# Expert weights of a mixture of experts: down weights in 2 MB loads of 16 KB per partition, in six double slots

## The edit

The down weights are viewed with four rows of an expert in each partition (512 rows a load, 16 KB per partition), and each load fills a double slot, like the gate/up loads. So a pair has four down loads of 2 MB instead of eight of 1 MB. The down products go through half of the rows of both experts (4 MB) at a time, and wait for both loads of that half before its first product. `last_use` says which count of `chunk_used` frees a double slot. The activation is transposed in the matching order of rows.

```diff
-        up_landed = [sem(f"up_landed{n}") for n in range(RING // 2)]
-        down_landed = [None] * 4 + [sem(f"down_landed{n}") for n in range(4, RING)]
+        pair_slot_landed = [sem(f"pair_slot_landed{n}") for n in range(RING // 2)]
...
+        def last_use(n):
+
+            if n < 2 * UP_CHUNKS:
+                return n + 1
+            at = n - 2 * UP_CHUNKS
+            return 2 * UP_CHUNKS + at // 4 * 4 + 2 + at // 2 % 2
...
-        down_v = w_down[0].rearrange("e (c p k) n -> e c p (k n)", k=2, p=P)
+        down_v = w_down[0].rearrange("e (c p k) n -> e c p (k n)", k=4, p=P)
...
             def ring_down(experts, n):
-                e, c = experts[n % 2], (n - 2 * UP_CHUNKS) // 2
-                src = down_v[bass.ds(e, 1), c].rearrange("e p n -> p (e n)")
-                sp_.dma_start(ring[:, slot_of(n), :], src).then_inc(down_landed[slot_of(n)], 16)
+                slot, at = slot_of(n), n - 2 * UP_CHUNKS
+                src = down_v[bass.ds(experts[at // 2 % 2], 1), at // 4].rearrange("e p n -> p (e n)")
+                sp_.dma_start(ring[:, slot:slot + 2, :].rearrange("p a n -> p (a n)"), src)\
+                    .then_inc(pair_slot_landed[slot // 2], 16)
...
                 for n in range(start, 2 * UP_CHUNKS, 2):
-                    used(sp_, p - 1, n + 1 + RING) if n < RING else used(sp_, p, n + 1 - RING)
+                    used(sp_, p - 1, last_use(n + RING)) if n < RING else used(sp_, p, last_use(n - RING))
                     ring_up(experts, n)
-                for n in range(2 * UP_CHUNKS, PAIR_CHUNKS):
-                    used(sp_, p, n - RING)
+                for n in range(2 * UP_CHUNKS, PAIR_CHUNKS, 2):
+                    used(sp_, p, last_use(n - RING))
                     ring_down(experts, n)
...
-                for c in range(DOWN_CHUNKS):
-                    chunk = 2 * UP_CHUNKS + 2 * c
-                    pair_landed(pe, p, chunk)
-                    pair_landed(pe, p, chunk + 1)
-                    for kk in range(2):
-                        f = 2 * c + kk
+                for c in range(DOWN_CHUNKS // 2):
+                    for b in range(2):
+                        pair_landed(pe, p, 2 * UP_CHUNKS + 4 * c + 2 * b)
+                    for kk in range(4):
+                        f = 4 * c + kk
                         for n in range(2):
                             for b in range(2):
-                                at = kk * D + n * BANK
+                                at = kk % 2 * D + n * BANK
+                                chunk = 2 * UP_CHUNKS + 4 * c + 2 * b + kk // 2
...
-                                if kk == 1 and n == 1:
+                                if kk % 2 == 1 and n == 1:
                                     last.then_inc(chunk_used, 1)
```

More of the change, by code:

```diff
@@ L278, in weights, with slot_fills @@
             return ring[:, slot_of(n), :] if at is None else extra[at]
-        def up_fills(p, n):
+        def slot_fills(p, n):
             slot = slot_of(n) // 2
-            if slot < 2:
-                return 1 if first(p) else p * 2 + (-1 if n < RING else 0) + 1
-            return p if slot < 4 and not first(p) else p + 1
+            skipped = (slot < 2 and not (first(p) and n < RING)) or (2 <= slot < 4 and not first(p))
+            return p * 2 + (1 + (n >= RING) - skipped)
         def pair_landed(pe, p, n):
[L290 to L297, removed]
+            at = extra_of(p, n)
+            if at is not None:
+                pe.wait_ge(extra_landed[at // 2], 16 * (p + 1))
+            else:
+                pe.wait_ge(pair_slot_landed[slot_of(n) // 2], slot_fills(p, n) * 16)
+        def last_use(n):
[3 more added lines that the diff above has]
+            return 2 * UP_CHUNKS + at // 4 * 4 + 2 + at // 2 % 2
         def used(eng, p, n):
@@ L366, in ring_up @@
                 slot = slot_of(n)
-                up_pair(experts, n, ring[:, slot:slot + 2, :].rearrange("p a n -> p (a n)"), up_landed[slot // 2])
+                up_pair(experts, n, ring[:, slot:slot + 2, :].rearrange("p a n -> p (a n)"),
+                        pair_slot_landed[slot // 2])
             def ring_down(experts, n):
-                e, c = experts[n % 2], (n - 2 * UP_CHUNKS) // 2
-                src = down_v[bass.ds(e, 1), c].rearrange("e p n -> p (e n)")
-                sp_.dma_start(ring[:, slot_of(n), :], src).then_inc(down_landed[slot_of(n)], 16)
+                slot, at = slot_of(n), n - 2 * UP_CHUNKS
+                src = down_v[bass.ds(experts[at // 2 % 2], 1), at // 4].rearrange("e p n -> p (e n)")
+                sp_.dma_start(ring[:, slot:slot + 2, :].rearrange("p a n -> p (a n)"), src)\
+                    .then_inc(pair_slot_landed[slot // 2], 16)
             sp_.wait_ge(lru_split, 1)
@@ L390, in _ @@
                 ring_up((2, 3), n)
-            for n in range(2 * UP_CHUNKS, PAIR_CHUNKS):
-                used(sp_, 0, n - RING)
+            for n in range(2 * UP_CHUNKS, PAIR_CHUNKS, 2):
+                used(sp_, 0, n + 1 - RING)
                 ring_down((0, 1), n)
@@ L1136, in gate_up @@
                     chunk = UP_CHUNKS * b + k
-                    pair_landed(pe, p, chunk)
+                    if k % 2 == 0:
+                        pair_landed(pe, p, chunk)
                     for n in range(2):
@@ L1155, in turn_act @@
                 pe.wait_ge(act_made, p * 2 + b + 1)
-                turns = act_sb[:, b, :].rearrange("s (c p k) -> s c k p", k=2, p=P)
+                turns = act_sb[:, b, :].rearrange("s (p k) -> s k p", k=4)
                 for j in range(4):
-                    last = pe.transpose(pair_ps[0][:, j * P:(j + 1) * P], turns[:, j // 2, j % 2, :], ident[:, :])
+                    last = pe.transpose(pair_ps[0][:, j * P:(j + 1) * P], turns[:, j, :], ident[:, :])
                 last.then_inc(act_turned, 1)
@@ L1185, in experts @@
                 pe.wait_ge(put_made, p + 1)
-                for c in range(DOWN_CHUNKS):
-                    chunk = 2 * UP_CHUNKS + 2 * c
-                    pair_landed(pe, p, chunk)
-                    pair_landed(pe, p, chunk + 1)
-                    for kk in range(2):
-                        f = 2 * c + kk
+                for c in range(DOWN_CHUNKS // 2):
[3 more added lines that the diff above has]
+                        f = 4 * c + kk
                         for n in range(2):
                             for b in range(2):
-                                at = kk * D + n * BANK
+                                at = kk % 2 * D + n * BANK
+                                chunk = 2 * UP_CHUNKS + 4 * c + 2 * b + kk // 2
                                 last = pe.matmul(pair_ps[0][SLOTS * b:SLOTS * (b + 1), n * BANK:(n + 1) * BANK],
                                                  actT[:, b, f % 4, SLOTS * (f // 4):SLOTS * (f // 4 + 1)],
-                                                 weights(p, chunk + b)[:, at:at + BANK], start=(f == 0), stop=(f == 7),
+                                                 weights(p, chunk)[:, at:at + BANK], start=(f == 0), stop=(f == 7),
                                                  skip_group_check=True)
-                                if kk == 1 and n == 1:
+                                if kk % 2 == 1 and n == 1:
                                     last.then_inc(chunk_used, 1)
```

## The computation

```python
def expert_block(args):                       # for each of 32 experts, its tokens (top 4 of 32)
    xb, e = args
    gu = xb @ w_gate_up[e] + b_gate_up[e]     # [1024, 2048] float32: 8 MB an expert
    g_ = jnp.minimum(gu[..., ::2], SWIGLU_LIMIT)
    u_ = jnp.clip(gu[..., 1::2], -SWIGLU_LIMIT, SWIGLU_LIMIT)
    act = (u_ + 1.0) * (g_ * jax.nn.sigmoid(SWIGLU_ALPHA * g_))
    return act @ w_down[e] + b_down[e]        # [1024, 1024] float32: 4 MB an expert
...
out = jax.ops.segment_sum(yrows * row_gate, row_tok, ...)[:t]
```

## Where the time went without the edit

| what | value |
|---|---|
| median of 3 runs | 1343.31 us (1342.94 to 1343.6) |
| the profiled execution | 1343.19 us |
| its span in the profile | 1341.3 us |
| TensorE matmuls | 1197.7 us busy, 89% |
| gate/up products, L1141 | 1984 matmuls, 445.8 us; idle before them 36.7 us, 35.9 us of it for gate/up loads |
| down products, L1195 | 1024 matmuls, 223.3 us; idle before them 13.6 us, for ScalarE |
| gate/up loads into the ring | 124 of 2048 KB, 22.6 us from issue to landing |
| down loads | 128 of 1024 KB, 24.8 us |

### One profiled run, no edit

How to read it: one execution, slowest core, us unless ns; L and a number is a source line. 1 busy time by engine, 2 the same in 40 slices (tenths; PEclk the granted TensorE clock), 3 DMA queues, 4 the chain that set the end, 5 groups by cost and what they waited for, 6 DMA issues and landing times.

```text
span 1341.3 us, 15598 instructions
## 1 busy us (share of the span) xinstructions
PE 1197.7 (89%) x6158; PEld 651.2 (49%) x6158; DVE 396.8 (30%) x728; ACT 243.7 (18%) x371; POOL 237.3 (18%) x127
## 2 busy tenths in 40 slices
PE   5978779898989999999999898888989888898987
PEld 5878768677864443434434242333424243242423
DVE  2847997642441221111211110121111012111102
ACT  3567344345430000000000000000000000000001
POOL 6648665677430000000000000000000000000000
PEclk8989899999989998999999999999999999999999
DMA  7434433334597999999999999999999999999995
GB/s 220 139 118 126 135 117 126 126 128 156 225 375 288 394 425 415 426 424 428 424 429 425 428 424 426 428 423 430 424 429 424 426 428 424 428 425 428 425 426 238
DMA packets 78035, 454.48 MB, mean 339 GB/s; under 512 B 6704, under 2 KB 35568, under 8 KB 45232
## 3 DMA queue, kind: packets, MB, share of 16 engines
q1 hardware_dynamic: 75568, 451.00, 82.5%
q0 software_dynamic: 688, 1.86, 0.6%
q10 hardware_dynamic: 1744, 1.14, 0.3%
HBM read 452.92 MB, written 1.05 MB: 338 GB/s over the span
## 4 chain that ended last, share of the span: by engine, by line
PE 51%; DMA 21%; issue 13%; POOL 10%; DVE 3%; ACT 1%; SPq 0%; POOLq 0%; DVEq 0%
DMA ring<-in_w_gate_up_dram 21%; PE misc L1141 19%; PE misc L1195 17%; POOL w_lo L486 9%; PE misc L1113 5%; PE wide L864 2%; PE wide L842 2%; PE wide L1120 1%; PE wide L871 1%; PE misc L1129 1%; DVE scratch L1614 1%; DVE scratch L1630 1%; ACT scratch L779 1%; PE misc L1158 1%; DMA ring<-in_w_in_dram 0%
## 5 line engine op out<-in xcount | busy, mean ns | idle before, releaser
L1141 PE MATMUL misc<-ring,scratch 128*64 128x512 f32 x1984 | 445.8, 598 | 36.7 <-DMA ring<-in_w_gate_up_dram 35.9
L1141 PEld LDWEIGHTS misc<-ring,scratch 128*64 128x64 f32 x1984 | 134.7, 137 | 330.6 <-issue 252.4
L486 POOL TENSOR_TENSOR w_lo<-ring,w_hi 128x1024 fp32r<-128x1024 f32 x88 | 223.6, 2560 | 135.7 <-ACT w_hi L577 135.4
L1195 PE MATMUL misc<-ring,scratch 128*64 128x512 f32 x1024 | 223.3, 593 | 13.6 <-ACT scratch L779 13.6
L1613 DVE TENSOR_SCALAR scratch<-misc 128x512 f32<-128x512 f32 x32 | 22.1, 692 | 519.6 <-PE misc L1141 519.6
L1195 PEld LDWEIGHTS misc<-ring,scratch 128*64 128x64 f32 x1024 | 84.6, 137 | 141.3 <-issue 139.5
L577 ACT ACTIVATE w_hi<-ring 128x1024 fp32r<-128x1024 f32 x88 | 92.2, 1055 | 107.4 <-PE wide L842 55.5
L842 PE MATMUL wide<-aT_hi,w_hi 128*128 128x256 f32 x384 | 82.4, 298 | 17.9 <-ACT w_hi L577 15.5
L842 PE MATMUL wide<-aT_lo,w_hi 128*128 128x256 f32 x384 | 81.2, 295 | 0.0
L1113 PE MATMUL misc<-scratch,xn 128*128 128x128 f32 x544 | 70.5, 290 | 11.3 <-DVE scratch L1614 9.0
L1113 PEld LDWEIGHTS misc<-scratch,xn 128*128 128x128 f32 x544 | 67.3, 201 | 15.1 <-issue 13.6
(11 more groups left out here) (278 smaller groups left out, 972.7 us busy)
## 6 DMA issues: line engine op xcount, KB each, us to landing
ring<-in_w_gate_up_dram SPq DMA_DIRECT2D x124, 2048.0 KB, 22.6
ring<-in_w_down_dram SPq DMA_DIRECT2D x128, 1024.0 KB, 24.8
ring<-in_w_in_dram SPq DMA_DIRECT2D x20, 1024.0 KB, 5.4
ring<-in_w_kv_dram SPq DMA_DIRECT2D x8, 1024.0 KB, 5.1
ring<-in_w_out_dram SPq DMA_DIRECT2D x8, 1024.0 KB, 5.0
ring<-in_w_q_dram SPq DMA_DIRECT2D x4, 1024.0 KB, 5.0
ring<-in_w_o_dram SPq DMA_DIRECT2D x4, 1024.0 KB, 5.0
xbc<-in_w_gate_up_dram SPq DMA_DIRECT2D x2, 2048.0 KB, 12.2
```

The source lines that it names most:

```text
L486: pool.tensor_tensor(w_lo[:, n % UNITS, :, :], slot_view(slot)[:, KH * half:KH * (half + 1), :], w_hi[:, n % UNITS, :, :], ALU.subtract).t ...
L1141: last = pe.matmul(ps[SLOTS * half:SLOTS * (half + 1), n * BANK:(n + 1) * BANK], xsel[:, k, SLOTS * b:SLOTS * (b + 1)], weights(p, chunk)[ ...
L1195: last = pe.matmul(pair_ps[0][SLOTS * b:SLOTS * (b + 1), n * BANK:(n + 1) * BANK], actT[:, b, f % 4, SLOTS * (f // 4):SLOTS * (f // 4 + 1) ...
```

## Expected

The prediction took the weight stream, not TensorE, to bound the expert stage. Its terms were 1343.3 + 2.4 (ramp) + 2.1 (end) = 1347.8, shaded to 1347.3 us because fewer loads may save a trifle; range 1342.0 to 1350.5.

## Measured

The edit hardly moved the run time (+0.14%).

| | before | after |
|---|---|---|
| median of 20 runs each | 1342.95 us | 1344.6 us |
| ratio after to before | | 1.0014, 95% interval 1.0008 to 1.002 |
| span of the profiled execution | 1341.3 us | 1342.6 us |
| steady period of a pair of experts | 59.04 us | 58.76 us |

The kernel became 1.65 us slower: little, but clear of noise.

A forecast was written before the change was run, and what follows sets the result against it.

The forecast's parts named there:

- The bound: Expert stage: bound by the weight stream, not TensorE; a pair of experts still costs 59.1 us at 426 GB/s.
- The ramp: First pair: next load waits for all down products, 3.4 us more idle stream, 1.0 us regained at 520 us: +2.4 us.
- The end: Last pair: second half of the down products waits for the last down weights, 1326.0 instead of 1323.9: +2.1 us.
- larger packets and fewer down loads should buy nothing visible: Weight stream: same bytes at 426 GB/s with 8 KB or 16 KB packets, so no gain; fewer loads perhaps a trifle.
- strongest way to the other side: Whole weight stream: 8 KB packets really cost the share of 1.02 against 1.00; 6.3 us comes back, for 1341.5 us.

## Review

### Why the prediction was right, and where its sum was not

The forecast was 1347.3 us, 4.0 us slower than before, in a range from 1342.0 to 1350.5 us. The kernel took 1344.6 us: slower, as forecast, but by 1.65 us. The chance of 0.60 stood on slower by over 0.2%; what came, a change within 0.2%, had 0.26. The range of 8.5 us was wide against such an effect, and that the time lies in it owes something to that width: one term of the sum was wrong.

**The bound was right.** The prediction said that the stream of weights sets the pace of the experts and that a pair stays at about 59.1 us. It went from 59.04 to 58.76 us, with the DMA share at 1.01 in both kernels. Neither the wait for 4 MB nor the later release shows in the steady state: put into the kernel before one at a time, they left a pair at 59.04 and 59.07 us.

**The ramp was right, but not whole.** It said that the slots freed late in the first pair leave the stream idle 3.4 us longer, with 1.0 us won back soon after, +2.4 us. The kernel after shows 167 GB/s from 450 to 460 us where there were 324, and 424 at 520 us where there were 383: 3.7 less 1.0, +2.7 us. It missed a second short stretch: from 560 to 570 us the stream moved 383 GB/s where there were 431, 1.1 us more (2.5 us with the late release alone). With the late release alone, the kernel before took 1345.72 us instead of 1343.68, +2.0 us.

**The end was right in kind.** It said that the second half of the last down products would wait for the last landing, +2.1 us. With that wait alone the kernel before took 1345.37 us, +1.7 us. In the kernel after TensorE stood idle for 2.39 us there, and then the 32 matmuls took 8.78 us where the 32 before them took 7.09, at a mean granted clock of 0.80, so partly at 2.4 GHz and partly at 1.2. The forecast had no term for the clock:

```profile
1313.88 7.09 PE L1200 MATMUL misc<-ring,scratch 128*64 128x512 f32 x32 [0.69 <-ACT scratch L783]
1323.36 8.78 PE L1200 MATMUL misc<-ring,scratch 128*64 128x512 f32 x32 [2.39 <-DMA ring<-in_w_down_dram]
```

```profile
1323.40:1332.10 8.70, 8.70 (x32) 3.06 (x32) 0.00 (x0) 0.00 (x0) 0.00 (x0) 0.80 0.01 2
```

**The step that failed: "larger packets and fewer down loads should buy nothing visible".** It was read from two windows of the kernel before, one mostly of 8 KB packets and one mostly of 16 KB, both 426 GB/s, and only 0.5 us were allowed for fewer loads. The two together took 0.28 us off each pair, 0.25 us of it the longer packets: an estimated 3.5 to 3.9 us over some 14 pairs. With everything as in the change but 8 KB runs inside the 2 MB loads, the kernel took 1348.76 us (ratio 1.0035 to before, against 1.0014 for the change), and a pair 59.01 us instead of 58.76. The number of loads, cut in both of these, made 0.03 us at most. The windows hid part of it since they were cut at the time when TensorE started on the last gate/up load, about 2 us after that stretch of the stream had ended; so each mixed both kinds of packet. Cut 1.7 us earlier they differ by 2 GB/s, some 0.1 us in 19.7, still less than the period shows:

```profile
891.40:911.10 19.70, 17.87 (x102) 9.43 (x100) 5.18 (x11) 1.99 (x4) 0.00 (x0) 1.00 1.02 425
911.10:950.40 39.30, 35.27 (x152) 11.59 (x149) 4.01 (x9) 1.23 (x2) 0.00 (x0) 1.00 1.00 427
```

The prediction named the gain as its strongest way to the other side, by the DMA share of 1.02 against 1.00 in the same windows, and priced it at 6.3 us; 3.5 to 3.9 us came. It was neither nothing nor large enough to pay for the rest.

The Trainium skill, in "DMA: Bandwidth & Descriptors", section "Why small descriptors are slow (HBM only)", tells of a small fixed overhead per packet and of its weight at 256 bytes. The trace agrees in kind and shows it at 8 KB: 512 fewer packets a pair, 32 on each of 16 DMA engines, for 0.25 us, about 8 ns each. By the same page, section "Anatomy of one DMA — SWDGE (gpsimd) path", which is about DMAs issued from GpSimd, the semaphore write that ends a DMA is nearly free. The loads here are issued from SyncE; the 0.03 us at most for four fewer loads a pair agrees.

**The main cause** of the +1.65 us: two steps of the ring became coarser at the two ends of the expert stage, where the stream does not hide them, and the longer packets gave back most of this, but not all. With both coarser steps and 8 KB packets the kernel took 5.1 us more than before (3.0 to 6.4 by its interval), with both and the 16 KB packets of the change 1.65 us more. So the packets gave back 3.4 us; 14 pairs at 0.25 us make 3.5.

Put into the kernel before one at a time, the late release cost 2.0 us (1.1 to 3.4) and the wait for 4 MB 1.7 us (0.7 to 3.0). They make 3.7 us, 1.4 us less than the two together, and the intervals are wider than that. The profiled executions, one of each kernel, add up better when they are counted from the start of the first pair's down products to the end, so that the stages before drop out. The starts are 444.46 us before and 443.55 after, and 443.31 with the late release alone; then with the wait alone and with both on 8 KB packets:

```profile
444.76 13.95 PE L1196 MATMUL misc<-ring,scratch 128*64 128x512 f32 x64 [0.69 <-ACT scratch L779]
```

```profile
444.86 13.95 PE L1200 MATMUL misc<-ring,scratch 128*64 128x512 f32 x64 [0.69 <-ACT scratch L783]
```

With the spans of 1341.3, 1342.6, 1344.1, 1344.4 and 1348.1 us in the same order, the late release alone is 4.0 us longer than before, the wait alone 2.8, both on 8 KB packets 6.4, and the change 2.2.

How much of the price is the clock stays open. Of the eight second halves of down products from 900 us on in the kernel after, each behind a wait of some 2.3 us, four took 8.78 us and four 7.09. Of its 20 executions, the nine with a mean granted clock of 0.969 to 0.971 have a median of 1345.71 us, and the eleven with 0.973 to 0.975 one of 1344.47 us; yet the profiled one, whose last half was slow, took 1344.37 us. What decides it was not tried.

### What to carry to other kernels

When a stream of loads bounds a kernel, price longer packets by the period between landings over many rounds, not by two short windows: 0.3 us in 59 is below what such a window resolves, and yet it added up to some 3.5 us here. In this kernel, coarser units of the ring cost nothing while the queue was deep and were paid where it was empty: at its first turn, where the release of a slot starts the stream again, and at its last, where the last unit must land whole. Count both ends against the gain per round times the number of rounds.

### What the runs showed of the hardware that was not expected

- Loads that write only 64 neighbouring partitions ran at half the rate: 198 to 216 GB/s at a busy share of about 1.0, where loads over 128 partitions ran at 416 to 428. Two such loads issued one behind the other on SyncE's queue, one for each half, did not make up for it, and the kernel took 1741.73 us, 29% more by its ratio. The Trainium skill, "SBUF — State Buffer", section "Door 1: The DMA port swizzle (why `[64,N]` ≈ `[32,N]`)", says that the rate depends on how many of the 16 ports to SBUF the partitions reach; by its formula the first 64 partitions reach eight of them. The half rate agrees.
- The number of loads cost next to nothing: 0.03 us at most for four loads in a pair of 59 us, no more than kernels with the same loads differ by, while 512 packets more in the same bytes cost 0.25 us.
- TensorE's granted clock fell after idle times of only some 2.3 us, in some pairs and not in others of the same execution: 32 matmuls took 7.09 us or up to 8.78 us behind the same wait, and the mean down matmul went from 593 to 616 ns.
